# The causal triangle of the guard rows: from a TensorE matmul to VectorE's maximum

**Profile.** The page is one execution under the profiler, slowest core; times in us unless marked ns, Lnnn a source line. Parts: engine busy times, 40 slices in busy tenths (PEclk is TensorE's granted clock), DMA queues, the critical chain, the costliest instruction groups (busy, mean ns, idle before and its releaser), DMA issues.

```text
span 2678.9 us, 48904 instructions; the slowest of 8 cores (2641.7 to 2678.9 us)
## 1 busy us (share of the span) xinstructions
PE 2581.0 (96%) x19360; PEld 1493.2 (56%) x19360; DVE 1482.2 (55%) x2890; ACT 1396.0 (52%) x2894; POOL 280.2 (10%) x366
## 2 busy tenths in 40 slices
PE   6999999998999999999998999999999999999998
PEld 3667777776444444444446677777654444444444
DVE  6878888785335633233257888887733383122112
ACT  5567878786225753145216878787752283112111
POOL 1110101110110011011001101020201001100100
PEclk9889999996999999999999999999989999999999
DMA  7111020503243897366223111132214268744532
GB/s 171 13 25 18 10 25 7 69 6 56 24 45 96 226 151 113 111 117 100 51 78 41 26 18 18 18 47 32 33 29 43 24 204 163 112 101 103 72 41 101
DMA packets 228943, 183.47 MB, mean 68 GB/s; under 512 B 107818, under 2 KB 198444, under 8 KB 228716
## 3 DMA queue, kind: packets, MB, share of 16 engines
q0 software_dynamic: 199712, 87.05, 26.9%
q1 hardware_dynamic: 29004, 93.29, 10.6%
HBM read 233.52 MB, written 33.55 MB: 100 GB/s over the span
## 4 chain that ended last, share of the span: by engine, by line
PE 84%; DVE 7%; DMA 5%; issue 2%; ACT 2%; SPq 0%; POOL 0%; DVEq 0%; ACTq 0%; POOLq 0%
PE ps L1087 22%; PE ps L1102 11%; PE ps L1024 8%; PE ps L848 8%; PE ps L911 8%; PE ps L973 8%; PE ps L877 7%; PE ps L1041 4%; PE ps L922 4%; DVE pmax L1376 3%; DMA xin<-x 1%; DMA qk<-mrow 1%; DMA x1s<-tst 1%; PE ps L853 1%; DVE tst L1277 1%
## 5 line engine op out<-in xcount | busy, mean ns | idle before, releaser
L1376 DVE TENSOR_REDUCE pmax<-ps 128x1 f32<-128x512 f32 (+3 forms) x1280 | 725.9, 605 | 233.9 <-PE ps L973 123.1
L1197 ACT ACTIVATE pbf<-ps 128x512 bf16<-128x512 f32 (+1 forms) x1152 | 609.9, 578 | 214.0 <-PE ps L848 157.3
L1087 PE MATMUL ps<-reg,wgu 128*128 128x512 bf16 x2816 | 612.2, 379 | 0.3 <-DMA wgu<-w_up 0.3
L1087 PEld LDWEIGHTS ps<-reg,wgu 128*128 128x128 bf16 x2816 | 274.5, 98 | 327.1 <-issue 0.7
L848 PE MATMUL ps<-qk,qk 82*128 82x256 bf16 (+1 forms) x2304 | 441.5, 278 | 14.9 <-DMA qk<-mrow 14.9
L973 PE MATMUL ps<-qk,qk 80*128 80x512 bf16 (+3 forms) x1280 | 431.0, 360 | 12.6 <-DVE pmax L1376 6.2
L877 PE MATMUL ps<-vv,pbf 128*128 128x129 bf16 (+1 forms) x4352 | 381.4, 212 | 5.8 <-ACT pbf L1197 3.5
L877 PEld LDWEIGHTS ps<-vv,pbf 128*128 128x128 bf16 x4352 | 298.6, 101 | 119.5 <-ACT pbf L1197 26.4
L1522 DVE TENSOR_TENSOR actT<-ps,sg 128x512 bf16<-128x512 f32 x176 | 121.6, 691 | 408.8 <-PE ps L1087 392.8
L1102 PE MATMUL ps<-Wd,actT 128*128 128x512 bf16 x1408 | 309.3, 379 | 4.0 <-DVE actT L1522 4.0
L1261 ACT ACTIVATE sg<-ps 128x512 f32<-128x512 f32 x176 | 105.2, 598 | 371.1 <-PE ps L1087 370.9
(11 more groups left out here) (114 smaller groups left out, 2565.8 us busy)
## 6 DMA issues: line engine op xcount, KB each, us to landing
xin<-x SPq DMA_DIRECT2D x51, 512.0 KB, 5.1
wgu<-w_gate POOLq DMA_DIRECT2D x44, 512.0 KB, 6.9
wgu<-w_up POOLq DMA_DIRECT2D x44, 512.0 KB, 9.0
x1s<-tst SPq DMA_DIRECT2D x32, 512.0 KB, 3.6
xin<-x1s SPq DMA_DIRECT2D x32, 512.0 KB, 3.9
y<-tst SPq DMA_DIRECT2D x32, 512.0 KB, 2.9
wsl<-w_in POOLq DMA_DIRECT2D x48, 256.0 KB, 5.9
Wd<-w_down POOLq DMA_DIRECT2D x22, 512.0 KB, 11.6
```

The source lines that it names most:

```text
L1087: ins = e.matmul(ps[:, b0 + up, :], lhsT=wg[:, kc, w0:w0 + 128], rhs=h2T[:, kc, cs], start=(kc == 0), stop=(kc == 7))
L1197: ins = e.activation(out=PBF[us % NPB][:, 0:w], in_=ps[:, us % 3, 0:w], func=AF.Exp)
L1376: ins = e.tensor_reduce(out=pmax[a][:, qt, pc:pc + 1], in_=ps[:, bank, 0:nk], axis=AX.X, op=ALU.max)
```

**Old kernel.**

| | us |
|---|---|
| measured times (two runs) | 2689.81 and 3047.57, median 2868.69 |
| profiled execution, its own time | 2680.44 |
| span of its slowest core (core 3) | 2678.9 |
| TensorE busy (PE) | 2581.0, 96% |
| TensorE weight loads (PEld) | 1493.2, 56% |
| VectorE busy (DVE) | 1482.2, 55% |
| ScalarE busy (ACT) | 1396.0, 52% |
| GpSimd busy (POOL) | 280.2, 10% |
| VectorE maxima of the guard (L1376), 1280 of them | 725.9 |
| PE scores of the guard (L973), 1280 of them | 431.0 |

**Reference program.**

```python
def probs(q, k):
    qc = lax.dynamic_slice_in_dim(q, t0, QB, axis=2)
    logits = jnp.einsum('bhqd,bhkd->bhqk', qc, k).astype(jnp.float32) * scale + bias[None]
    return jax.nn.softmax(jnp.where(causal, logits, NEG), axis=-1)
...
lo = jnp.where(so[None, :] <= tq[:, None], lo, NEG)
p = jax.nn.softmax(jnp.concatenate([lp, lo], axis=-1), axis=-1).astype(v.dtype)
```

**Patch.** For all diagonal pieces but those of group 0, set 0, the second matmul is dropped. VectorE reads the scores with a constant tile of zeros that ends in the triangle, adds them, writes the sum to a scratch tile in bf16 and takes its maximum, in one `tensor_tensor_reduce`; it first waits for its own pass two before. The constant, 128x512 in bf16, is loaded once per sequence. The planner counts no triangle for these pieces, so its order can differ. The program is built with `Bacc` in place of `Bass`, which has this operation.

```diff
+    zerotri = np.zeros((128, 512), np.float32)
+    zerotri[:, 384:] = negtri.T
...
+def diagonal_of(step):
+    return step[4] == step[3] // 4
+
+def masked_by_pe(seq, step):
+    return step[1] == 0 and step[2] == 0
...
-            diagonal = columns(128) if kind == "gr" and step[4] == step[3] // 4 else 0
+            diagonal = columns(128) if kind == "gr" and diagonal_of(step) and masked_by_pe(0, step) else 0
...
-    nc = bass.Bass("TRN2", target_bir_lowering=False)
+    nc = bacc.Bacc("TRN2", target_bir_lowering=False)
...
+    zerotri = ar.alloc("zerotri", [128, 512], BF16)
...
+    masked = [TST[1][:, 256 * i:256 * i + 256].bitcast(BF16) for i in range(2)]
...
+                add_mask = diagonal and masked_by_pe(seq, step)
                 ins = e.matmul(ps[:, bank, 0:k1 - 512 * pc], lhsT=q[0:80, qt * 128:(qt + 1) * 128],
-                               rhs=kx[0:80, 512 * pc:k1], start=True, stop=not diagonal)
+                               rhs=kx[0:80, 512 * pc:k1], start=True, stop=not add_mask)
                 if free:
                     ins._wait_ge(*free)
-                if diagonal:
+                if add_mask:
                     ins = e.matmul(ps[:, bank, k1 - 512 * pc - 128:k1 - 512 * pc], lhsT=negtri[:], rhs=ident[:],
                                    start=False, stop=True)
...
-                ins = e.tensor_reduce(out=pmax[a][:, qt, pc:pc + 1], in_=ps[:, bank, 0:nk], axis=AX.X, op=ALU.max)
+                if diagonal_of(step) and not masked_by_pe(seq, step):
+                    if (g, a, qt) == (0, 1, 0):
+                        e.wait_ge(s_zt, 16 * (seq + 1))
+                        if seq > 0:
+                            stored(e, s_ys, seq - 1, 15)
+                    done = BASE[seq]["dve"] + n.number - 2
+                    if done > 0:
+                        e.wait_ge(s_edve, done)
+                    ins = e.tensor_tensor_reduce(out=masked[n.number % 2][:, 0:nk], in0=ps[:, bank, 0:nk],
+                                                 in1=zerotri[:, 512 - nk:512], scale=1.0, scalar=LOWEST,
+                                                 op0=ALU.add, op1=ALU.max, accum_out=pmax[a][:, qt, pc:pc + 1])
+                else:
+                    ins = e.tensor_reduce(out=pmax[a][:, qt, pc:pc + 1], in_=ps[:, bank, 0:nk], axis=AX.X, op=ALU.max)
...
+            e.dma_start(out=zerotri[:], in_=c_zerotri).then_inc(s_zt, 16)
```

More of the change, by code:

```diff
@@ L2 @@
 import ml_dtypes
+import concourse.bacc as bacc
 import concourse.bass as bass
@@ L89, in _host_consts @@
         "c_qx": qx.astype(bf), "c_kx": kx.astype(bf), "c_ident": ident.astype(bf),
-        "c_negtri": negtri.astype(bf), "c_pairsum": pairsum.astype(bf),
+        "c_negtri": negtri.astype(bf), "c_pairsum": pairsum.astype(bf), "c_zerotri": zerotri.astype(bf),
     }
@@ L543, in build @@
     c_pairsum = din("c_pairsum", [65, 8, 72], BF16)
+    c_zerotri = din("c_zerotri", [128, 512], BF16)
     y = nc.dram_tensor("y", [nseq, T, D], F32, kind="ExternalOutput").ap()
@@ L631, in build @@
     woT = ar.alloc("woT", [128, 8, D], BF16)
+    zerotri = ar.alloc("zerotri", [128, 512], BF16)
     wm_mark = wgu_mark - 2 * 24 * 128 * 2
-    assert ar.mark() <= wm_mark
+    assert ar.mark() <= wm_mark, (ar.mark(), wm_mark)
     ar.reset(wm_mark)
@@ L682, in build @@
     s_vv1 = sem("ones_beside_v")
+    s_zt = sem("zeros_and_triangle_loaded")
     s_wf = [sem("first_weights_%d" % i) for i in range(3)]
@@ L962, in attention_pass @@
                 k1 = min(512 * (pc + 1), 128 * (qt + 1))
-                diagonal = pc == qt // 4
+                diagonal = diagonal_of(step)
                 if pc == 0 and qt == 0 and a == 0:
```

**After the run.** Change in run time: +12.5%.

The changed kernel is slower: the ratio of its times to those of the kernel before is 1.1252, with a 95% interval of 1.1231 to 1.1273. Its four lowest times are 3017.09, 3017.39, 3019.81 and 3022.68 us, mean 3019.2 us; the eight times of the kernel before that compare with them are 2677.13 to 2689.81 us, mean 2683.3 us, so some 336 us were added. (In some executions of any kernel here the four cores of one die run at a lower clock, 0.84 against 0.94 in the one of 3280.85 us, and take longer; the medians over all runs, 3081.98 us after and 2684.76 us before, hold such executions, the means, ranges and ratios of this text do not.) The profiled execution after took 3018.55 us, and its slowest core has a span of 3016.7 us.

What follows compares the result with a forecast made beforehand. The prediction took TensorE to bound the kernel where the change acts. From 2689.8 us it took 27 for the triangles and the clock and added 5 for guard banks freed later: 2668 us, range 2640 to 2705.

Steps and rivals of the forecast that it cites:

- The cost on VectorE: Guard rows in attention: 480 combined passes, 100 ns more each, 48 us in all; guard banks free later, giving back about 5 us.
- The strongest rival: Attention: combined pass streams operands at half rate, 232 us more on VectorE, ending near 2750 us; slower by over 2%: 0.09.
- The work saved on TensorE: Guard rows in attention: 480 of 512 triangle matmuls leave TensorE, 55 ns each, 26 us gained if nothing else moves.
- the new order: Order of steps from the kernel's own planning with cheaper diagonal pieces: worth a few microseconds either way.

**Why the prediction was wrong.**

The forecast was 2668 us, 22 us under the time before; the measured ratio was 1.1252, some 336 us over the time before.

**The main cause was not in it.** The change replaces the program class `Bass` by `Bacc`, to have the combined operation, and the sum gave this line no term. With it the table loads of ScalarE are placed otherwise. Before, the kernel had 45 loads, none of them ahead of an `Exp`; after, every `Ln` and every `Exp` of the 192 scale computations got a load of its own, 407 in all, at 1283 ns each. The kernel before with that one line changed and nothing else took 3015.36 and 3021.84 us (ratio 1.1268), all of the loss. The changed kernel with its tables loaded by hand, 45 loads, came back to a ratio of 1.0015.

Beyond these 1283 ns a load added little: `Ln` started 1.30 us after its load did (1011.82 to 1013.12), and four loads made a row tile 5.12 us longer, against 4 x 1.283 = 5.13 us.

**Why 464 us of ScalarE became 338 us of span.** ScalarE was busy in 52% of the span, but the average hides the stages. Each stage is taken here from its first matmul to that of the next, on the slowest core, both sequences together:

| stage | loads added | their time, us | stage longer by, us |
|---|---|---|---|
| up to the first score matmul | 32 | 41 | 31.7 |
| attention | 128 | 164 | 157.6 |
| merge | 0 | 0 | -0.1 |
| output projection | 106 | 136 | 121.0 |
| feed-forward | 96 | 123 | 27.6 |
| whole span | 362 | 464 | 337.8 |

The kernel with the class alone changed has each of these stages within 5 us of the changed kernel's. The output projection had ScalarE busy in 56.2 of 69 us already; with four loads a row tile ScalarE became the bound there. In attention ScalarE was not the bound, yet the loads cost nearly their whole time: a scale holds up the exponentials of the score tiles for two loads (near 323 us on core 2 it took 3.20 us from its first load to the end of its `Exp`, 323.38 to 326.58, with the next exponential at 326.60; before, 0.62 us, 322.80 to 323.42), and TensorE stood idle 164 us in place of 36. The waits for the exponentials themselves were 67.7 us over the kernel after, 3.5 us before; the rest of that idle time is spread over many waits and was not taken apart. In the feed-forward part most of the loads were hidden.

**The cost on VectorE was in the sum, but too large.** The estimate was 100 ns more for each combined pass, 48 us in all, of which 5 us were to reach the time. The pass lasts as long as the plain maximum, 685 ns at a width of 512 and 551 at 384, against 685 and 552. Its accumulator read has a record of 83 ns, but starts 75 ns before the record of its pass ends (medians of the 480), and here the next operation starts with it, at 308.03. VectorE in the changed kernel with tables by hand (start, duration, engine, line):

```profile
307.42 0.68 DVE L1413 CUSTOM_DVE_ANT_0 tst<-ps,zerotri 128x512 bf16<-128x512 f32 x1
308.03 0.08 DVE L1413 DVE_READ_ACCUMULATOR2_ANT pmax<- 128x1 f32 x1
308.03 1.88 DVE L1417 TENSOR_REDUCE pmax<-ps 128x1 f32<-128x512 f32 x3
```

Over all eight cores VectorE was busy 1480.5 us in that kernel, and 1476.5 us in the one that only leaves the triangles out, in the same order of steps: 4 us more, or 8 ns a pass. The times of the two kernels, with ratios of 1.0015 and 1.0007, cannot be told apart. The strongest rival, a pass at half the rate that ends near 2750 us, did not happen; that the kernel was slower at all had another reason.

**The work saved on TensorE was sized about right, the new order was not.** With the 480 matmuls left out TensorE's busy time fell by 26.5 us on core 3, against 26 by their spacing of 55 ns; its mean over the eight cores fell by 17.1 us, from 2563.4 to 2546.3. The time stayed the same all the same (ratio 1.0007), also without the combined pass. The forecast gave the planner's new order "a few microseconds either way". With the triangles left out and the old order kept, the kernel took 0.9963 of the time before (0.9925 to 1.0001), against 1.0007 in the new order. The changed kernel with tables by hand took 2658.07 and 2664.52 us in the old order, 0.9936 of the time before on that chip (2661.3 against 2678.4 us), against 1.0015 in the new order. So the new order costs some 12 to 21 us, about what the triangles are worth: with the old one 10 and 17 us of the forecast gain of 22 arrive. These are three and two runs, and the first of the two differences is not clear of its intervals by itself; that both kernels, and the mean of all their cores, move the same way is what speaks for it. Why the planner's new order is the worse one was not taken apart.

**What to carry to other kernels.**

A change of the program class, an import or a compile path is part of the change: before its arithmetic is weighed, count on each engine the instructions that nobody wrote, table loads first. An engine that is 52% busy over the whole span can be the bound of one stage with a few microseconds more per tile (here 5.12 us more per row tile of the output projection), and one that is not the bound can still hold up the one that is (here attention got 157.6 us longer); so extra work on it is priced stage by stage (here between 22% and 96% of it reached the time). Where a planner lays out the order, hold the order fixed while one cost is tested, because a new order can be worth as much as the cost (here some 12 to 21 us, about what the triangles are worth).

**What the runs showed that was not expected.**

- A table load costs 1283 ns of ScalarE in every one of the traces, with no spread. The operation behind it starts 1.29 us after it began, for all but three loads of each core: the first one and the two ahead of a `Sigmoid`, where it starts later.
- TensorE has 480 fewer matmuls after the change and is yet busy 83 us longer (2664.2 against 2581.0). Where it waited more it was granted a lower clock, 0.85 against 1.00 in the output projection, and some of its matmuls there took longer: 379 ns at the median in both, but at most 634 ns against 390.
- A custom two-operand pass with an accumulator output is two records, the pass and a read of 73 to 85 ns. The read starts 67 to 78 ns before the record of its pass ends in the changed kernel with tables by hand, and ends 6 to 13 ns behind it; so 480 of them, 40 us by their records, left VectorE's busy time nearly as it was in that kernel (1482.0 us against 1482.2 before).
